# Split rows for an mLSTM state factor, and another order of the first normalisation, in a two-layer backbone

**Profile.** How to read it: one execution, slowest core, us unless ns; L and a number is a source line. 1 busy time by engine, 2 the same in 40 slices (tenths; PEclk the granted TensorE clock), 3 DMA queues, 4 the chain that set the end, 5 groups by cost and what they waited for, 6 DMA issues and landing times.

```text
span 1829.0 us, 29439 instructions; the slowest of 8 cores (1808.2 to 1829.0 us)
## 1 busy us (share of the span) xinstructions
PE 1668.6 (91%) x10668; PEld 838.4 (46%) x10808; DVE 781.2 (43%) x1177; ACT 687.9 (38%) x1038; POOL 366.3 (20%) x417
## 2 busy tenths in 40 slices
PE   5488888899999999999997889889999999999999
PEld 3244445644444444444434435564444444444454
DVE  1468673764455422111135866466454541122111
ACT  4455687342225411111144468844222551111111
POOL 2155212631101010000004720263110101100000
PEclk9689997899999999999998999989999999999999
DMA  9930767679335054535554045753933505343552
GB/s 221 181 104 21 104 93 112 83 123 154 35 41 69 1 70 51 58 32 48 55 64 157 9 72 86 105 71 73 182 35 41 70 1 69 51 58 32 71 90 58
DMA packets 226108, 139.61 MB, mean 76 GB/s; under 512 B 103472, under 2 KB 209840, under 8 KB 225968
## 3 DMA queue, kind: packets, MB, share of 16 engines
q0 software_dynamic: 190000, 95.33, 43.4%
q1 hardware_dynamic: 35968, 42.38, 7.5%
HBM read 211.52 MB, written 21.50 MB: 127 GB/s over the span
## 4 chain that ended last, share of the span: by engine, by line
PE 71%; DVE 10%; ACT 7%; issue 6%; DMA 3%; another core or an unknown queue 1%; POOL 0%; DVEq 0%; ACTq 0%; SPq 0%; POOLq 0%
PE bank L1299 25%; PE bank L1315 12%; PE bank L1228 12%; PE bank L1247 4%; PE bank L1268 4%; ACT PT_u L1486 3%; PE bank L950 2%; DMA xtmp_u<-xin 2%; PE bank L936 1%; PE bank L999 1%; DMA wb_u<-w_in 1%; DVE ntmp_u L1686 1%; DVE ssq_u L1708 1%; PE bank L803 1%; DMA vcs_u<-cv 1%
## 5 line engine op out<-in xcount | busy, mean ns | idle before, releaser
L1299 PE MATMUL bank<-hT_u,wb_u 128*128 128x512 bf16 x2070 | 454.1, 379 | 2.2
L1299 PEld LDWEIGHTS bank<-hT_u,wb_u 128*128 128x128 bf16 x2112 | 206.4, 98 | 249.4 <-issue 1.1
L1228 PE MATMUL bank<-hT_u,wb_u 128*128 128x512 bf16 x1130 | 256.5, 381 | 5.1 <-DVE mergedT_u L2110 3.1
L2129 DVE TENSOR_TENSOR hid_u<-bank,fsl_u 128x512 bf16<-128x512 f32 x132 | 90.9, 691 | 348.4 <-ACT fsl_u L1615 348.4
L1315 PE MATMUL bank<-hid_u,wb_u 128*128 128x512 bf16 x1033 | 232.4, 379 | 1.2
L1615 ACT ACTIVATE fsl_u<-bank 128x512 bf16<-128x512 f32 x132 | 78.7, 597 | 354.6 <-PE bank L1299 353.8
L1486 ACT ACTIVATE PT_u<-bank 128x1024 bf16<-128x1024 f32 x176 | 168.1, 1032 | 37.0 <-PE bank L936 35.8
L1228 PEld LDWEIGHTS bank<-hT_u,wb_u 128*128 128x128 bf16 x1152 | 112.7, 98 | 142.0 <-issue 8.1
L1595 ACT ACTIVATE sg_u<-bank 128x512 f32<-128x512 f32 x144 | 85.5, 597 | 243.7 <-PE bank L1228 236.4
L1315 PEld LDWEIGHTS bank<-hid_u,wb_u 128*128 128x128 bf16 x1056 | 103.3, 98 | 119.7
L616 POOL DMA_DIRECT2D wb_u<-w_f x44 | 38.5, 890 | 435.0 <-PE bank L1299 357.2
(11 more groups left out here) (203 smaller groups left out, 2106.4 us busy)
## 6 DMA issues: line engine op xcount, KB each, us to landing
wb_u<-w_f POOLq DMA_DIRECT2D x44, 512.0 KB, 9.3
wb_u<-w_ada POOLq DMA_DIRECT2D x20, 1024.0 KB, 10.6
xs<-xT_u SPq DMA_DIRECT2D x6, 2048.0 KB, 22.4
wb_u<-w_in POOLq DMA_DIRECT2D x48, 256.0 KB, 6.6
xT_u<-xs SPq DMA_DIRECT2D x6, 2048.0 KB, 18.8
wb_u<-w_f POOLq DMA_DIRECT2D x16, 704.0 KB, 9.5
xtmp_u<-xin SPq DMA_DIRECT2D x12, 512.0 KB, 8.3
wb_u<-w_in POOLq DMA_DIRECT2D x6, 1024.0 KB, 36.6
```

What stands on the lines that cost most here:

```text
L1228: mm = pe.matmul(banks[(6 * i + gi) % 8][:], lhsT=gv[:, k, gi * 128:(gi + 1) * 128], rhs=self.hT[:, k, tok], start=(k == 0), stop=(k == 7))
L1299: mm = pe.matmul(banks[(2 * i + gv) % 8][:], lhsT=wv[:, k, c0:c0 + 128], rhs=self.hT[:, k, tok], start=(k == 0), stop=(k == 7))
L2129: dve.tensor_tensor(out=self.hid[:, j, nt * 512:(nt + 1) * 512], in0=self.banks[(2 * i + 1) % 8][:], in1=self.fsl[i % 2][:], op=ALU.mult). ...
```

**Starting point.**

| | before |
|---|---|
| time, median of 3 (lowest, highest) | 1833.52 us (1832.72, 1833.92) |
| profiled execution: its time, its span | 1830.51 us, 1829.0 us (core 2, the slowest; cores 1808.2 to 1829.0) |
| TensorE busy, granted clock | 1668.6 us (91%), 0.958 |
| VectorE, ScalarE, GpSimd busy | 781.2, 687.9, 366.3 us |
| chain that ended last | TensorE 71%, VectorE 10%, ScalarE 7%, issue 6%, DMA 3% |

**Reference program.**

```python
h = rmsnorm(x, norm1_g) * (1 + scale1) + shift1      # scale, shift: silu(c) @ w_ada + b_ada
qa, ka, va, qm, km, vm, om, gm, fu, bg = split(h @ w_in)
attn = attend(rope(rmsnorm(qa)), [cache_k, rope(rmsnorm(ka))], [cache_v, va])
hm   = mlstm_fw(qm, km, vm, gm) + mlstm_bw(...)      # chunkwise, 4 heads x 64
fo   = real(fft2(fu))
x = x + gate1 * ((g_a*(attn@w_pa) + g_m*(sig(om)*rmsnorm(hm)@w_pm) + g_f*(fo@w_pf)) @ w_out)
x = x + gate2 * swiglu(rmsnorm(x) * (1 + scale2) + shift2)
```

**Modification.** Three things. A third buffer `ntmp` for the normalisation's products, taken in turn by a running number. At the start, the third block's sums of squares go ahead of the `w_ada` matmuls, ScalarE computes all three reciprocal roots before the first normalised block, and VectorE's first three products go ahead of the evictions of the `w_ada` slabs. And VectorE forms the difference "stabiliser before the chunk minus the token's own" in fp32, splits it into three bf16 rows `Dsp` in four new pieces (18 to 21, with two casts on GpSimd), and one matmul of `Dsp` stands for the two of before. `Dsp` lies where `uT` lies, which is done with by then.

```diff
@@ pe_begin
+        self.pe_sums(pe, range(16, 24), FSUM[2])
         pe.wait_ge(self.scT_set, 1)
         for s in range(4):
...
             self.pe_ada(pe, self.adab[s]..., self.banks[7][:, 0:8])
-        self.pe_sums(pe, range(16, 24), FSUM[2])
@@ act_affine
-        in_=self.ntmp[k % 2][:]
+        in_=self.ntmp[(24 * ni + nt * 8 + k) % 3][:]
@@ act_qkv
         if l == 0:
             rsqrt(0)
+            rsqrt(1)
+            rsqrt(2)
             act.wait_ge(self.modd_set, 2)
             self.act_norm1(act, l, 0)
-            rsqrt(1)
-            rsqrt(2)
@@ dve_begin
         dve.wait_ge(self.d_pv, 16)
+        self.dve_norm1(dve, 0, 0, 0, 3)
         for s in range(4):
             self.dve_ada(dve, 0, s, self.banks[7][:, 0:8])
@@ dve_scale
-        if i >= 2:
-            dve.wait_ge(self.n_hT, i - 1)
+        if i >= 3:
+            dve.wait_ge(self.n_hT, i - 2)
@@ dve_qkv
-            self.dve_norm1(dve, l, 0)
+            self.dve_norm1(dve, l, 0, 3, 8)
@@ pe_mcore, exponents
-                        pe.matmul(out, lhsT=negf[:, r * 128 + 64:r * 128 + 192], rhs=self.Asp[:, tok], start=True, stop=False, ...)
-                        mm = pe.matmul(out, lhsT=onef[:, r * 128 + 64:r * 128 + 192], rhs=self.Asp[:, prev:prev + 1].to_broadcast([128, 128]),
-                                       start=False, stop=True, ...)
+                        mm = pe.matmul(out, lhsT=onef[:, r * 128 + 64:r * 128 + 192], rhs=self.Dsp[:, tok], start=True, stop=True)
@@ pool_program: casts of the split, in attention
             self.pool_A(pool, l, 1)
...
+            self.pool_D(pool, l, 1)
             self.pool_a(pool, l, 2)
             self.pool_A(pool, l, 2)
+            self.pool_D(pool, l, 2)
+    def pool_D(self, pool, l, part):
+        pool.wait_ge(self.g_D, 2 * l + part)
+        if part == 1:
+            pool.memset(self.Dsp[64:128, :], 0.0)
+        pool.tensor_copy(out=self.Dsp[0:64, :], in_=self.t1[:, 0:T]).then_inc(self.g_yD, 1)
@@ dve_gates: pieces 18 to 21 at units 56, 59, 66 and 75, piece 13 at 61 (was 59), 14 at 63 (was 62)
+        if piece == 18:   # forward rows: three subtractions, 12 partitions
...
+        if piece == 19:   # backward rows: two subtractions, 12 partitions
...
+        if piece == 20:   # first remainder, 64 x 1536
...
+        if piece == 21:   # second remainder, 64 x 1536
...
```

More of the change, by code:

```diff
@@ L98, in _fills @@
     return out
-GATE_AT = {u: n for n, u in enumerate((9, 12, 14, 19, 31, 33, 35, 39, 42, 44, 49, 52, 54, 59, 62, 64, 69, 72))}
+GATE_AT = dict(zip((9, 12, 14, 19, 31, 33, 35, 39, 42, 44, 49, 52, 54, 56, 59, 61, 63, 64, 66, 69, 72, 75),
+                   (0, 1, 2, 3, 4, 5, 6, 7, 8, 9, 10, 11, 12, 18, 19, 13, 14, 15, 20, 16, 17, 21)))
 NTO = (1, 2, 0)
@@ L330, in mem_mixers @@
             self.rtb = sb(sub, "rtb", [128, 12, 2, 16], F32)
+            ntmp2 = sb(sub, "ntmp2", [128, 512], F32)
         with contextlib.ExitStack() as sub:
@@ L352, in mem_mixers @@
             self.uT = sb(sub, "uT", [128, 2, T], BF16)
+        with contextlib.ExitStack() as sub:
+            self.Dsp = sb(sub, "Dsp", [128, T], BF16)
         self.hmT = sb(ph, "hmT", [128, 2, T], BF16)
@@ L356, in mem_mixers @@
         self.fsin = sb(ph, "fsin", [128, 512], F32)
+        self.ntmp.append(ntmp2)
         self.ABt += self.ABt[0:4]
@@ L405, in semaphores @@
         self.g_ya, self.g_yA, self.g_em = sem("g_ya"), sem("g_yA"), sem("g_em")
-        self.g_z = sem("g_z")
+        self.g_z, self.g_D, self.g_yD = sem("g_z"), sem("g_D"), sem("g_yD")
         self.k_tr, self.k_tc, self.k_e, self.k_d = sem("k_tr"), sem("k_tc"), sem("k_e"), sem("k_d")
@@ L1060, in pe_mcore @@
         one, neg = self.sel[:, 0, :, :], self.sel[:, 1, :, :]
-        onef, negf = one.rearrange("p r c -> p (r c)"), neg.rearrange("p r c -> p (r c)")
+        onef = one.rearrange("p r c -> p (r c)")
         def exponents(i):
@@ L1088, in exponents @@
                     tok = slice(t * 128, (t + 1) * 128)
-                    prev = T if st["first"] else (t * 128 - 1 if d == 0 else (t + 1) * 128)
                     for p in range(2):
@@ L1092, in exponents @@
                         out = banks[6][:, (2 * d + p) * 128:(2 * d + p + 1) * 128]
-                        pe.matmul(out, lhsT=negf[:, r * 128 + 64:r * 128 + 192], rhs=self.Asp[:, tok], start=True, stop=False,
-                                  skip_group_check=True)
-                        mm = pe.matmul(out, lhsT=onef[:, r * 128 + 64:r * 128 + 192], rhs=self.Asp[:, prev:prev + 1].to_broadcast([128, 128]),
-                                       start=False, stop=True, skip_group_check=True)
+                        mm = pe.matmul(out, lhsT=onef[:, r * 128 + 64:r * 128 + 192], rhs=self.Dsp[:, tok], start=True, stop=True)
                 mm.then_inc(self.k_d, 1)
@@ L1387, in act_affine @@
         act.wait_ge(self.n_tm, 24 * ni + nt * 8 + k + 1)
-        act.activation(out=self.hT[:, k, block * 512:(block + 1) * 512], in_=self.ntmp[k % 2][:], func=AF.Identity,
+        act.activation(out=self.hT[:, k, block * 512:(block + 1) * 512], in_=self.ntmp[(24 * ni + nt * 8 + k) % 3][:], func=AF.Identity,
                        scale=self.mod(l, j, sname, k), bias=self.mod(l, j, shname, k)).then_inc(self.n_hT, 1)
@@ L1682, in dve_scale @@
             dve.wait_ge(self.n_rt, 3 * ni + nt + 1)
-        if i >= 2:
-            dve.wait_ge(self.n_hT, i - 1)
+        if i >= 3:
+            dve.wait_ge(self.n_hT, i - 2)
         block = NTO[nt] if ni % 2 == 0 else nt
-        dve.tensor_tensor(out=self.ntmp[k % 2][:], in0=self.xT[:, k, block * 512:(block + 1) * 512], in1=self.nrs[nt][:],
+        dve.tensor_tensor(out=self.ntmp[i % 3][:], in0=self.xT[:, k, block * 512:(block + 1) * 512], in1=self.nrs[nt][:],
                           op=ALU.mult).then_inc(self.n_tm, 1)
@@ L1949, in dve_gates @@
             dve.wait_ge(self.g_yA, 2 * l + 1)
+            dve.wait_ge(self.g_D, 2 * l + 1)
             dve.scalar_tensor_tensor(out=Agt[:], in0=self.Asp[0:64, :], scalar=c2, in1=Agt[:], op0=ALU.mult, op1=ALU.add).then_inc(
                 self.g_A, 1)
+        if piece == 18:
+            dve.wait_ge(self.g_A, 2 * l + 1)
+            dve.wait_ge(self.g_neg, 2 * l + 1)
+            for t0, n in ((1, 3), (5, 7)):
+                dve.tensor_tensor(out=t1[0:12, t0 * 128:(t0 + n) * 128].rearrange("p (t c) -> p t c", c=128),
+                                  in0=Agt[0:12, t0 * 128 - 1:(t0 + n - 1) * 128:128].unsqueeze(2).to_broadcast([12, n, 128]),
+                                  in1=Agt[0:12, t0 * 128:(t0 + n) * 128].rearrange("p (t c) -> p t c", c=128), op=ALU.subtract)
+            dve.tensor_tensor(out=t1[0:12, 512:640], in0=Agt[0:12, T:T + 1].to_broadcast([12, 128]), in1=Agt[0:12, 512:640],
+                              op=ALU.subtract)
+        if piece == 19:
+            dve.tensor_tensor(out=t1[32:44, 0:11 * 128].rearrange("p (t c) -> p t c", c=128),
+                              in0=Agt[32:44, 128:T:128].unsqueeze(2).to_broadcast([12, 11, 128]),
+                              in1=Agt[32:44, 0:11 * 128].rearrange("p (t c) -> p t c", c=128), op=ALU.subtract)
+            dve.tensor_tensor(out=t1[32:44, 11 * 128:T], in0=Agt[32:44, T:T + 1].to_broadcast([12, 128]), in1=Agt[32:44, 11 * 128:T],
+                              op=ALU.subtract).then_inc(self.g_D, 1)
+        if piece == 20:
+            dve.wait_ge(self.g_yD, 2 * l + 1)
+            dve.scalar_tensor_tensor(out=t1[:, 0:T], in0=self.Dsp[0:64, :], scalar=c2, in1=t1[:, 0:T], op0=ALU.mult,
+                                     op1=ALU.add).then_inc(self.g_D, 1)
+        if piece == 21:
+            dve.wait_ge(self.g_D, 2 * l + 2)
+            dve.wait_ge(self.g_yD, 2 * l + 2)
+            done(dve.scalar_tensor_tensor(out=self.Dsp[0:64, :], in0=self.Dsp[0:64, :], scalar=c3, in1=t1[:, 0:T], op0=ALU.mult,
+                                          op1=ALU.add))
         if piece == 15:
```

**Effect.** About level: a run takes 0.26% more time than it did.

| | before | after |
|---|---|---|
| time against before (ratio, 95% interval) | 1 | 1.0026 (1.0015 to 1.0036) |
| median of the runs counted | 1833.5 us | 1838.3 us |
| profiled execution: its time, its span | 1830.51, 1829.0 us | 1842.06, 1840.5 us |
| spans of the cores | 1808.2 to 1829.0 us | 1817.4 to 1840.5 us |
| attention, start of the first exponential to start of the last, mean of 8 cores: layer 0, layer 1 | 106.4, 102.4 us | 109.2, 106.0 us |

Some executions of either kernel are up to 14% longer, with one die at a lower clock; ratios and medians here leave them out. The ratio says 4.8 us slower (0.0026 x 1833.5). The forecast was 1831.0 us, in a range of 1826.8 to 1833.8. The two profiled executions are further apart than that: the spans of the eight cores by 8.4 us on the mean, of which the attention stages of both layers have about 6.5 us and the mLSTM stages about 2.

What follows compares the result with a forecast made beforehand. Engines waiting for weights and each other bound the start, a loop across engines the state stage. Gains of 0.3 + 1.7 + 1 less 0.5 made 2.5 us: 1831.0 us expected, between 1826.8 and 1833.8.

Steps and rivals of the forecast that it cites:

- The cost of the split rows: Attention stages: about 9 us more VectorE work each, where it mostly waits, and 3 us on GpSimd; costs about 0.5 us.
- the early gain of the start: Layer 0's first projection starts near 65 us, 4 to 5 us earlier; the later value load leaves some 0.3 us.
- 1.5 to 2 us from the third buffer in the rest of the normalisation: Rest of the normalisation after the start: fewer waits between VectorE and ScalarE save 1.5 to 2 us.
- The matmuls taken away are off the loop: State stage: 80 overlapping matmuls of 0.22 us go away, but ScalarE's exponential ends later; at most 1 us for both layers.
- The longer time that the prediction named: Value load lands after 75 us, added VectorE passes delay attention's normalising: 1835 us; slower by over 0.2% had chance 0.11.

**Why the prediction was wrong.**

The forecast was 2.5 us faster; the kernel became 4.8 us slower. The main cause: VectorE's new pieces of work, which form and split the difference rows in attention, were placed ahead of the reciprocals of the sums of exponentials. With such a reciprocal and the product behind it VectorE empties the PSUM banks that TensorE needs next. With three of the four pieces moved one to three units later, and the work unchanged, the kernel went from 1.0026 (1.0015 to 1.0036) to 0.9991 (0.9981 to 1.0002) of the time before.

- **The cost of the split rows was put at 0.5 us for both layers, since VectorE mostly waits in attention.** This step failed. The amount of work was about right (9 us per layer were put, and VectorE's busy time rose by 14.7 us for both), but the share of idle time says nothing about when it is idle. Attention runs in 88 units per layer; just ahead of the reciprocal behind unit 57 VectorE had no idle time: the pass over the gate rows ended as the reciprocal began, in the kernel before too, and TensorE already waited 1.21 us there. A new piece in that place is paid in full: TensorE's wait became 2.94 us, and the distance from the reciprocal ten units earlier to this one grew by 1.6 us in layer 0 and 1.9 us in layer 1 (means of the cores), for a piece of about 1.7 us (270.79 to 272.46 us on the profiled core). That is 3.5 us, most of the loss. VectorE ran the reciprocal only after the piece that stands ahead of it in the program, though the reciprocal's input had been ready since 269.62 us: it starts at 272.46 us, where the piece ends. The Trainium skill says so too ("PSUM — Partial Sum Buffer", section "Engine vs sequencer instructions": the queues of ScalarE, VectorE and GpSimd are strict FIFO), and the trace agrees. A second misplaced piece, ahead of the reciprocal behind unit 67, lengthened TensorE's wait there from 0.51 to 1.15 us in layer 0. In all, the stretch of the last eight reciprocals became 2.9 and 3.6 us longer, of which about 1.2 us in layer 1 are open (below). With the pieces and GpSimd's part taken out the kernel took 1.0000 (0.9986 to 1.0013) of the time before.
- **Of the early gain of the start 0.3 us were to stay, because the load of the cached values goes out later.** The mechanism was right, the size was not. On the slowest core the squares of the first projection were put at 75.4 us and came at 75.59, from 75.67 before; that is luck, for on the mean of the eight cores they came at 76.2 us instead of 75.3, and at 76.2 to 76.9 us in the four kernels that were run with the new start. The load was to go out 3.3 us later and went out 4.4 us later (60.5 instead of 56.1 us, means), so the term was a loss of 0.9 us at this place. Where attention begins nothing of it is left (194.4 us, before 194.7). What was missed is a second bound: the projection was put near 65 us, but on the slowest core its weights land only at 69.5 us and it started at 69.92.
- **1.5 to 2 us from the third buffer in the rest of the normalisation.** Not there: the last product of layer 0's first normalisation was scaled and shifted by 108.2 us, before by 107.9 (means of the cores). On the slowest core the first four products of the next block took 4.66 us after the change and 4.65 before, one behind the other in both, so there was no wait for a buffer to save. With the changes of the start and the third buffer alone the kernel took 0.9997 (0.9986 to 1.0008) of the time before.
- **The matmuls taken away are off the loop, at most 1 us.** Borne out as far as the intervals reach, though the sum counted the whole 1 us as a gain, and nothing of it was seen: with the old matmuls put back beside the split rows the kernel took 1.0036 (1.0022 to 1.0050), against 1.0026 (1.0015 to 1.0036) without them. The mLSTM stages were not shorter after the change (60.9 and 56.4 us, before 59.3 and 55.9). Differences of this size say nothing: in the kernel that changes only the start, with the mLSTM of before, the stages took 60.8 and 55.1 us.
- **The longer time that the prediction named** (the value load lands later than 75 us, the added VectorE passes hold up the normalising of attention, 1835 us) had the right mechanism in its second half, with too small a price; a time more than 0.2% longer had been given a chance of 0.11. Its first half came as well (landing at 75.5 us on the mean of the cores) but cost no time that can be measured.

Open: in layer 1 about 1.2 us of the growth lies in the last ten units (10.5 instead of 9.3 us, mean of the cores; 9.3 to 12.5 us from core to core). On the profiled core TensorE idles 2.57 us there, in the middle of eight value matmuls of one unit, with no releaser shown. The kernel without the split rows had 10.1 us there, the one with the split rows and the old matmuls 9.6 and the one with the pieces moved 9.2, so this part does not follow the pieces, and its cause stays open. The single pieces were not moved one at a time; that the piece ahead of unit 57's reciprocal is the larger part is read from the distances.

**What to carry to other kernels.**

Before work is added to an engine that "mostly waits", find in its own timeline what stands right behind the new place. If that frees a buffer which the limiting engine waits for, the new work is paid in full; put it right behind the release instead, where the same work cost nothing measurable here. And before an early stage is made faster, list every load that must land before the next one starts: here two of them, weights at 69.5 us and cached values at about 75 us, held the gain back. And look at every core before a time at the start is called right.

**What the runs showed of the hardware.**

A short wait of TensorE was followed by a stretch at the lower of its two clocks. Windows of the profiled core in layer 0 (the granted clock stands behind the busy times of the engines, as a part of full speed), before:

```profile
core 2: us, PE busy (x) PEld busy (x) DVE busy (x) ACT busy (x) POOL busy (x), PEclk, DMA share, GB/s
272.60:282.00 9.40, 9.40 (x112) 5.41 (x112) 4.12 (x7) 6.87 (x7) 2.54 (x2) 0.50 0.72 112
282.70:292.00 9.30, 7.61 (x126) 4.61 (x127) 4.42 (x5) 8.78 (x10) 2.26 (x3) 1.00 0.99 139
```

and after:

```profile
273.70:278.50 4.80, 4.80 (x49) 2.68 (x50) 3.55 (x3) 3.32 (x4) 2.90 (x2) 0.50 1.05 174
279.30:283.40 4.10, 3.46 (x53) 1.97 (x51) 3.71 (x7) 3.50 (x4) 2.18 (x2) 1.00 0.01 2
285.90:292.00 6.10, 6.10 (x60) 3.36 (x60) 5.60 (x3) 4.55 (x6) 3.10 (x4) 0.50 0.71 93
```

Before, the clock was at 1.2 GHz (0.50) behind the wait of 1.21 us at unit 57, and at 2.4 GHz (1.00) from 282.7 us on; the wait of 0.51 us at 284.98 us did not change that. After, it was at 1.2 GHz behind the wait of 2.94 us, for a shorter time than before, and once more from 285.9 us, behind the second wait of 1.15 us. The ten units behind that wait, from reciprocal to reciprocal, took 10.7 us instead of 9.9. So on these rows the second wait was followed by a loss of 0.8 us on top of it, while the longer first wait did not keep the clock low for longer.

VectorE and GpSimd slow each other. In the kernel with the pieces moved, GpSimd's cast of the difference rows started at 287.91 us, while VectorE's pass over `asp` (1.81 us, from 287.71) was running, and took 2.93 us; VectorE's next pass, over `Asp` (two SBUF inputs), started at 289.44 us beside that cast and took 3.02 us. In the changed kernel the same cast took 1.46 us, started ahead of the pass over `asp`, and the same pass over `Asp` took 1.80 us with no cast beside it:

```profile
284.97 1.46 POOL L708 CAST Dsp_u<-t_u 64x1536 bf16<-64x1536 f32 x1 [1.74 <-DVE t_u L1983]
287.97 1.80 DVE L2006 SCALAR_TENSOR_TENSOR Asp_u<-Asp_u,pv_u,Agt_u 64x1540 bf16<-64x1540 bf16 x1
```

The Trainium skill ("SBUF — State Buffer", section "Who interferes with whom") describes a port pair that the two engines share and hold one at a time; these rows fit that, and no run here isolates it.
